# Stick-breaking attention with queries on partitions: running sums along the keys on VectorE, exponents turned on TensorE, dense products in half chunks

### What does this kernel compute?

```python
def stick_breaking_attention(q, k, v):
    ...
    def block(args):
        qblk, qi = args
        z = jnp.einsum('bhqd,bhkd->bhqk', qblk, kh).astype(jnp.float32) * scale
        strict = kidx[None, :] < qi[:, None]
        log_beta = jax.nn.log_sigmoid(z)
        log_1mb = jnp.where(strict, jax.nn.log_sigmoid(-z), 0.0)
        between = lax.cumsum(log_1mb, axis=3, reverse=True) - log_1mb
        a = jnp.exp(jnp.where(strict, log_beta + between, -jnp.inf))
        return jnp.einsum('bhqk,bhkd->bhqd', a, vh)
```

### What was edited?

The queries lie on the partitions and the keys in the columns. An item is a tile of 128 queries against up to 512 keys, the later keys first. The mask is added to the scores at once. VectorE makes the sums along the columns from the right with a scan, which begins with the value that the item before it left, and subtracts them from the scores. The exponents are transposed on TensorE (bank 6; in two rounds where an item has over two blocks), ScalarE exponentiates them on the way out of PSUM, and the value products add up over keys in bank 7, which ScalarE copies out once per 512 queries. The triangular product, the product with ones and the scaled accumulator are gone. The dense chunks of 24 products are cut into two parts of 12, at one item each; in the third unit some items have both parts, and its last three have none. The last chunk of the output projection runs after the last item's scores.

```diff
-    short = np.concatenate([np.eye(P), NEG * (i[None, :] > i[:, None]), NEG * (i[:, None] >= i[None, :])], axis=1).astype(np.float32)
+    short = np.concatenate([np.eye(P), NEG * (i[None, :] > i[:, None]), NEG * (i[None, :] >= i[:, None])], axis=1).astype(np.float32)
...
+                if part is not None and k // (KC // 2) != part:
+                    continue
...
+        SB_PARTS = {j: {s: [(c, s % 2)] for s in range(12) for c in [("qkv"[s // 4], N_DA + j + 1, s // 2 % 2)]} for j in range(2)}
+        SB_PARTS[2] = {s: [(("qkv"[n // 4], UNITS - 1, n // 2 % 2), n % 2) for n in ns]
+                       for s, ns in enumerate(((0, 1), (2, 3), (4,), (5,), (6, 7), (8,), (9,), (10,), (11,)))}
+        def sb_parts(j, s):
+            u = N_DA + j
+            parts = [(("t", u, h), None) for h in range(2)] if s == 0 and 0 < j < 3 else [(("t", u, 1), None)] if s == 0 and j == 0 else []
+            if j == 0 and s == 2:
+                parts += [(("o", u - 1, h), None) for h in range(2)]
+            if j == 3:
+                return ([(("w",) + WO_HALVES[s - 1], None)] if s > 0 else []) + ([(("ada", u, 0), None)] if s == SB_N - 1 else [])
+            parts = parts + SB_PARTS[j].get(s, [])
+            if s == (8 if j == 2 else 11):
+                parts = parts + [(("ada", u, 0), None)]
+            if j == 2 and s in (9, 10):
+                parts = parts + [(("t", u + 1, s - 9), None)]
+            return parts
...
-        SB_ITEMS = [(kb, half) for kb in range(4) for half in range(2)] + [(kb, 1) for kb in range(4, NT)]
+        SB_ITEMS = [(t, lo) for t in range(NT) for lo in (range(0, t + 1, 4))[::-1]]
...
+        def sb_rounds(g):
+            n = sb_item(g)[2]
+            return [(0, 1)] if n <= 2 else [(0,), (1,)]
...
+        def sb_scores(pe, g):
+            w, s = N_DA + g // SB_N, g % SB_N
+            t, lo, n, cols = sb_item(g)
+            if g >= 2:
+                pe.wait_ge(S("sb_e"), g - 1)
+            else:
+                pe.wait_ge(S("exp_done"), 2 * DA_N)
+            if s == 0:
+                pe.wait_ge(*chunk_done(("k", w, 1)))
+            q, k = heads(w)
+            diag = lo + n == t + 1
+            for hd in range(2):
+                r = slice(64 * hd, 64 * hd + 64)
+                m = pe.matmul(bank(2 + 2 * (g % 2) + hd)[:, :cols], q[r, t * P:(t + 1) * P], k[r, lo * P:lo * P + cols],
+                              start=True, stop=not diag)
+            if diag:
+                for hd in range(2):
+                    m = pe.matmul(bank(2 + 2 * (g % 2) + hd)[:, cols - P:cols], mask("ident"), mask("sb_mask"), start=False, stop=True)
+            m.then_inc(S("sb_z"), 1)
+        def sb_turn(pe, g, rd):
+            t, lo, n, cols = sb_item(g)
+            pe.wait_ge(S("sb_e"), g + 1)
+            if sb_turned(g, rd) > 1:
+                pe.wait_ge(S("sb_a"), sb_turned(g, rd) - 1)
+            else:
+                pe.wait_ge(S("tr_copied"), turned(DA_N - 1, 1))
+            hds = sb_rounds(g)[rd]
+            for x, hd in enumerate(hds):
+                for b in range(n):
+                    m = pe.transpose(bank(6)[:, (x * n + b) * P:(x * n + b + 1) * P], Eb[:, g % 2, hd, b * P:(b + 1) * P], cst("ident"))
+            m.then_inc(S("sb_turned"), 1)
+        def sb_values(pe, g):
+            w = N_DA + g // SB_N
+            t, lo, n, cols = sb_item(g)
+            if g % SB_N == 0:
+                pe.wait_ge(*chunk_done(("t", w, 1)))
+            pe.wait_ge(S("sb_a"), sb_turned(g, len(sb_rounds(g)) - 1))
+            last = lo == 0
+            first = lo + n == t + 1
+            if first and t % 4 == 0:
+                if g == 0:
+                    pe.wait_ge(S("o_evac"), 2 * N_DA)
+                else:
+                    pe.wait_ge(S("sb_o"), 2 * (w - N_DA) + t // 4)
+            for b in range(n):
+                for hd in range(2):
+                    m = pe.matmul(PS[64 * hd:64 * hd + 64, 7 * HALF + t % 4 * P:7 * HALF + (t % 4 + 1) * P],
+                                  values_of(w)[1][:, lo + b, 64 * hd:64 * hd + 64], AT[g % 2][:, hd, b * P:(b + 1) * P],
+                                  start=first and b == 0, stop=last and b == n - 1)
+            m.then_inc(S("sb_av"), 1)
         def sb_pe(pe, g):
             if g < SB_ALL:
-                w, s = N_DA + g // SB_N, g % SB_N
-                kb, lo, hi, diag = sb_item(g)
-                if g >= 2:
-                    pe.wait_ge(S("sb_a"), g - 1)
-                else:
-                    pe.wait_ge(S("exp_done"), 2 * DA_N)
-                if s == 0:
-                    pe.wait_ge(*chunk_done(("k", w, 1)))
-                q, k = heads(w)
-                for hd in range(2):
-                    r = slice(64 * hd, 64 * hd + 64)
-                    m = pe.matmul(bank(2 + 2 * (g % 2) + hd)[:, :hi - lo], k[r, kb * P:(kb + 1) * P], q[r, lo:hi],
-                                  start=True, stop=True)
-                m.then_inc(S("sb_z"), 1)
-                if g < 2:
-                    da_values(pe, DA_N - 2 + g)
-                for c in sb_chunks(g // SB_N, s):
-                    chunk_pe(pe, c)
-                if g == 0:
-                    da_turn(pe, DA_N - 1, turn_rounds(DA_N - 1))
-            if 1 <= g <= SB_ALL:
-                n = g - 1
-                kb, lo, hi, diag = sb_item(n)
-                pe.wait_ge(S("sb_sp"), n + 1)
-                for hd in range(2):
-                    b = bank(2 + 2 * (n % 2) + hd)
-                    m = pe.matmul(b[:, :hi - lo], cst("neg_tri"), sp[:, n % 2, hd, :hi - lo], start=False, stop=True,
-                                  skip_group_check=True)
-                    if diag:
-                        m = pe.matmul(b[:, :P], mask("ident"), mask("sb_mask"), start=False, stop=True, skip_group_check=True)
-                m.then_inc(S("sb_e"), 1)
-                if n in SB_CARRY:
-                    x = SB_CARRY.index(n)
-                    if x > 0:
-                        pe.wait_ge(S("sb_decay"), x)
-                    else:
-                        pe.wait_ge(S("o_evac"), 2 * N_DA)
-                    for hd in range(2):
-                        m = pe.matmul(PS[64 * hd:64 * hd + 64, 7 * HALF:7 * HALF + hi - lo], cst("ones")[:, 0:64],
-                                      sp[:, n % 2, hd, :hi - lo], start=True, stop=True)
-                    m.then_inc(S("sb_total"), 1)
-            if g >= 2:
-                n = g - 2
-                w = N_DA + n // SB_N
-                kb, lo, hi, diag = sb_item(n)
-                if n % SB_N == 0:
-                    pe.wait_ge(*chunk_done(("t", w, 1)))
-                if n > 0:
-                    pe.wait_ge(S("sb_acc"), n)
-                pe.wait_ge(S("sb_a"), n + 1)
-                for hd in range(2):
-                    m = pe.matmul(PS[64 * hd:64 * hd + 64, 6 * HALF:6 * HALF + hi - lo], values_of(w)[1][:, kb, 64 * hd:64 * hd + 64],
-                                  Aw[:, n % 2, hd, :hi - lo], start=True, stop=True)
-                m.then_inc(S("sb_av"), 1)
+                sb_scores(pe, g)
+            if g < 2:
+                da_values(pe, DA_N - 2 + g)
+            if 2 <= g < SB_ALL + 2:
+                sb_turn(pe, g - 2, 0)
+            if g < SB_ALL:
+                for c, part in sb_parts(*divmod(g, SB_N)):
+                    chunk_pe(pe, c, part)
+            elif g == SB_ALL:
+                chunk_pe(pe, CHUNK_ORDER[-1])
+            if g == 0:
+                da_turn(pe, DA_N - 1, turn_rounds(DA_N - 1))
+            if 3 <= g < SB_ALL + 3:
+                sb_values(pe, g - 3)
+            if 2 <= g < SB_ALL + 2 and len(sb_rounds(g - 2)) > 1:
+                sb_turn(pe, g - 2, 1)
...
+        def sb_weights(act, g, rd):
+            t, lo, n, cols = sb_item(g)
+            hds = sb_rounds(g)[rd]
+            if rd == 0 and g >= 2:
+                act.wait_ge(S("sb_av"), g - 1)
+            act.wait_ge(S("sb_turned"), sb_turned(g, rd))
+            act.activation(AT[g % 2][:, hds[0]:hds[-1] + 1, :cols], bank(6)[:, :len(hds) * cols].rearrange("p (h k) -> p h k", h=len(hds)), ACT.Exp)\
+                .then_inc(S("sb_a"), 1)
+        def sb_take_o(act, g):
+            w, t, lo = N_DA + g // SB_N, *SB_ITEMS[g % SB_N]
+            if t % 4 < 3 or lo > 0:
+                return
+            act.wait_ge(S("sb_av"), g + 1)
+            act.activation(yT[:, w, t // 4 * HALF:(t // 4 + 1) * HALF], bank(7), ACT.Copy).then_inc(S("sb_o"), 1)
...
                 act.activation(sb_cols(ab, g), sb_z(g), ACT.Abs).then_inc(S("sb_abs"), 1)
+            if 2 <= g < SB_ALL + 2:
+                sb_weights(act, g - 2, 0)
+            if g < SB_ALL:
                 act.wait_ge(S("sb_abs"), g + 1)
                 act.activation(sb_cols(ab, g), sb_cols(ab, g), ACT.Exp, scale=-1.0).then_inc(S("sb_exp"), 1)
...
-                act.activation(sb_cols(Aw, n), sb_z(n), ACT.Exp).then_inc(S("sb_a"), 1)
-                if n in SB_CARRY:
-                    if n >= 2:
```

(118 more changed lines are left out.)

21 lines of the change are left out of this document (8 added, 13 removed).

### What does the profiler show before the change?

One profiled execution on the slowest core, in us unless ns is written; L12 is line 12 of the kernel. 1 busy time (PEld: TensorE's weight loads), 2 busy tenths in 40 slices (PEclk: granted clock), 3 DMA queues, 4 the chain that ended last, 5 costly groups with the idle time before them and its releaser, 6 DMA issues.

```text
span 2441.2 us, 34782 instructions
## 1 busy us (share of the span) xinstructions
PE 2342.7 (96%) x14548; PEld 1771.8 (73%) x14548; DVE 1131.7 (46%) x1498; ACT 852.2 (35%) x1468; POOL 541.6 (22%) x244
## 2 busy tenths in 40 slices
PE   7999999999999998999999999999999999999997
PEld 4777765555578775878888888888767677778875
DVE  6776745446566244352112122122434656477554
ACT  4444455556535222142022122022333522354321
POOL 2321212111120221321212222222222122213221
PEclk9999999999999998999999999999999999999999
DMA  3211101103023010111111111112221001100022
GB/s 135 72 46 50 52 26 35 52 26 121 27 79 129 26 35 10 51 37 50 52 43 52 43 52 43 52 43 70 83 75 44 18 27 43 37 27 12 4 105 78
DMA packets 37276, 126.03 MB, mean 52 GB/s; under 512 B 3856, under 2 KB 4368, under 8 KB 36752
## 3 DMA queue, kind: packets, MB, share of 16 engines
q1 hardware_dynamic: 30864, 103.30, 13.7%
q10 hardware_dynamic: 6272, 20.69, 2.2%
HBM read 114.53 MB, written 8.91 MB: 51 GB/s over the span
## 4 chain that ended last, share of the span: by engine, by line
PE 87%; DVE 7%; ACT 4%; issue 1%; DMA 0%; ACTq 0%; DVEq 0%
PE PS L186 22%; PE PS L188 21%; PE PS L187 21%; PE PS L902 2%; PE PS L1906 2%; PE PS L887 2%; PE PS L739 1%; PE PS L762 1%; PE PS L1144 1%; PE PS L914 1%; PE PS L1121 1%; PE PS L927 1%; PE PS L320 1%; PE PS L1527 1%; DVE arena L401 1%
## 5 line engine op out<-in xcount | busy, mean ns | idle before, releaser
L186 PE MATMUL PS<-u_r,w_hi 128*128 128x512 f32 x1280 | 520.4, 407 | 8.7 <-DVE arena_r L196 3.5
L188 PE MATMUL PS<-u_r,w_lo 128*128 128x512 f32 x1280 | 505.6, 395 | 0.0
L196 POOL TENSOR_TENSOR w_lo<-w_raw,w_hi 128x1024 fp32r<-128x1024 f32 x143 | 360.8, 2523 | 587.6 <-ACT w_hi L192 581.6
L187 PE MATMUL PS<-arena_r,w_hi 128*128 128x512 f32 (+1 forms) x1152 | 439.3, 381 | 0.0
L235 POOL TENSOR_TENSOR w_hi<-w_raw,const 128x1024 fp32r<-128x1024 f32 x77 | 151.1, 1962 | 1202.3 <-PE PS L186 1050.9
L186 PEld LDWEIGHTS PS<-u_r,w_hi 128*128 128x128 f32 x1280 | 240.6, 188 | 87.9 <-issue 16.0
L188 PEld LDWEIGHTS PS<-u_r,w_lo 128*128 128x128 f32 x1280 | 240.8, 188 | 57.0
L187 PEld LDWEIGHTS PS<-arena_r,w_hi 128*128 128x128 f32 x1152 | 217.0, 188 | 43.2 <-issue 0.7
L186 PE MATMUL PS<-h_r,w_hi 128*128 128x512 f32 x512 | 210.5, 411 | 4.3 <-DVE u_r L409 4.0
L188 PE MATMUL PS<-h_r,w_lo 128*128 128x512 f32 x512 | 202.9, 396 | 0.0
L187 PE MATMUL PS<-y_r,w_hi 128*128 128x512 f32 x512 | 201.0, 393 | 0.0
(11 more groups left out here) (395 smaller groups left out, 3547.9 us busy)
## 6 DMA issues: line engine op xcount, KB each, us to landing
w_raw<-in_w SPq DMA_DIRECT2D x174, 512.0 KB, 3.6
arena<-in_w SPq DMA_DIRECT2D x10, 512.0 KB, 5.2
h<-in_xT ACTq DMA_DIRECT2D x1, 4096.0 KB, 14.3
u<-parked_stream ACTq DMA_DIRECT2D x1, 4096.0 KB, 13.0
out<-arena SPq DMA_DIRECT2D x16, 256.0 KB, 2.0
parked_stream<-h ACTq DMA_DIRECT2D x6, 512.0 KB, 2.7
h<-in_xT SPq DMA_DIRECT2D x8, 256.0 KB, 7.4
h<-in_xT ACTq DMA_DIRECT2D x8, 256.0 KB, 9.2
```

The source lines that it names most:

```text
L186: first = pe.matmul(out, a[0], b[0], start=start, stop=False)
L187: pe.matmul(out, a[0], b[1], start=False, stop=False)
L188: return first, pe.matmul(out, a[1], b[0], start=False, stop=stop)
L196: return e.tensor_tensor(out, x, hi_part.bitcast(F), ALU.subtract)
```

### What were the times without the change?

| | |
|---|---|
| median of three runs | 2451.89 us |
| profiled execution, its time | 2442.98 us |
| its span | 2441.2 us |
| TensorE busy | 2342.7 us (96%) |
| VectorE busy | 1131.7 us (46%) |
| ScalarE busy | 852.2 us (35%) |
| GpSimd busy | 541.6 us (22%) |
| mean granted TensorE clock | 0.992 |
| TensorE's share of the chain that ended last | 87% |

### What was predicted before the run?

The prediction took the stage to be bound by TensorE: -62 - 28 + 32 + 12 = -46 us of work, with 5 to 10 us of new waits and some old idle time removed, net about -41 us: 2411 us, range 2394 to 2430.

### What happened to the run time?

New time over old: 0.9861, so faster.

The changed kernel takes 2417.91 us (median of four runs, 2414.57 to 2420.63) against 2451.3 us before (median of four, 2450.37 to 2454.68): a ratio of 0.9861, 95% interval 0.9844 to 0.9878, or 33.4 us less. The profiled execution of after took 2417.01 us, its span is 2415.0 us.

The account below looks back on a forecast made before the run.

Parts of the forecast that it names:

- the new waits: Last items of the third unit, without half chunks: TensorE was expected to wait 5 to 10 us more for VectorE.
- the sum of the work: TensorE's work in the stage: -62 - 28 + 32 + 12 = -46 us.
- the triangular products: Taken off TensorE: 36 blocks of 128 columns a unit, four units, 1.72 us per 512 columns, worth 62 us.
- the products with ones: Sums taken off TensorE: 28 blocks a unit, four units, 1.01 us per 512 columns, worth 28 us.
- transposes: Added on TensorE: 288 transposes, four taking 0.44 us, so 32 us.
- dearer value products: On TensorE in 128-column pieces: 144 pairs of heads at 0.3 us, 43 us instead of 31, 12 us more.
- the half chunks: Dense products in halves over the items: take away some of the old 14 us idle; VectorE keeps up where present.
- VectorE's time for a full item: Scans and passes on VectorE: 4.9 us for a full item against some 6.3 us of TensorE.
- Bound by TensorE: The stage: TensorE busy 328.6 of 343 us, so its columns count; other engines matter only where it waits.
- The way to a slower kernel: Value products don't overlap (68 us, not 43), TensorE waits about 0.6 us an item, 30 us: 2461 us; slower 0.03.

### Why was the prediction right, and which of its steps missed?

The prediction was 2411 us, 41 us less than before, in a range of 2394 to 2430; the kernel took 2417.9 us, 33.4 us less. The mechanism was the one that it named: TensorE is busy nearly all the time, and the change takes more work off it than it puts on it. Of its terms, the new waits came out over twice as large as forecast, the clock was left out, and the sum of the work came so close by two errors that cancelled.

**TensorE's work is the main cause, and its sum was close in part by luck.** The prediction took 62 us for the triangular products and 28 us for the products with ones off TensorE, and put 32 us of transposes and 12 us of dearer value products in their place: 46 us less. Measured in the stage: 332.2 us busy before, 287.6 us after, 44.6 us less. That is the main cause of the 33.4 us. But a pair of value products takes 0.26 us and not 0.3 (37 us in all, not 43), and four transposes take 0.44 to 0.50 us (32 to 36 us in all, against 32), so by these prices the sum would be 48 to 52 us less. The measured busy time holds products that ran at a lower clock; an estimate from slices of 4 us, the busy time of each times the share of the clock that was missing, puts that at 8 us. The two errors nearly cancel.

**The waits were mis-sized.** The prediction expected 5 to 10 us of new waits, all at the end of the third unit, less some 2 us of the old idle time that the half chunks fill: about 5 us net. The net is 13.0 us (14.3 us idle before, 27.3 us after). The place was right: in 32 us there TensorE is idle for 12.3 us, in single waits of up to 4.5 us for the subtraction on VectorE, which is busy nearly without a gap with scans (2.4 us for both heads at 512 columns), two passes of 1.2 us, panel sums of 2.7 us and splits of 1.2 us. That it is VectorE's work was shown by cutting the panel sums by about 1.5 us each: the waits shrank by 1.6 and 1.4 us, and the kernel took 2413.7 us, 4.3 us less. VectorE's time for a full item, 4.9 us in the forecast, was right (1.2 + 2.4 + 1.2 us). A second place was not foreseen: at the end of the fourth unit TensorE is idle for another 4.7 us, 3.2 of it because its dense products, the adaptation sums and the last chunk of the output projection, wait for a bank that VectorE empties (an addition to h) only after scans and passes that come first in its order.

**The clock was left out.** The prediction counted every product at the price of the full clock. Behind these waits the granted clock fell from its upper level (2.4 GHz) to 0.50, the lower one (1.2 GHz), and a dense product that otherwise starts every 0.23 us started every 0.43 us. With ten products that nothing reads put into the waits the clock stayed at 1.00 there, and a stretch of 23.5 us took 21.3 us. The gain stays that small because the scores there come no earlier: VectorE sets their distance (8.6 us with and without). The kernel took 2415.4 us, 2.5 us less, but in its trace the time saved lies behind the stage, so this is no proof of a gain of the whole. The Trainium skill (TensorE: Matmul & The Clock Gate, "HAM oscillation — how this bites in real kernels") tells of DMA waits inside a kernel that let the clock fall, so that the work behind them starts cold. Here the waits are for VectorE, and the trace agrees: the granted clock was 1.00 up to 544 us, 0.74 from 544 to 548 us and 0.50 from 548 to 556 us, with a wait of 2.3 us just before 544.4 us and one of 4.2 us up to 553 us.

**The half chunks were priced too low.** The change also cuts the dense products into halves of 12, one at most items, where there had been whole chunks of 24 at some items and none at others. The prediction counted a share of the old idle time for this, some 2 us, and took it as a condition for VectorE to keep up. With whole chunks the changed kernel took 2428.7 us, 10.8 us more than with half chunks; in the kernel before, half chunks alone took it to 2444.7 us, 6.2 us less. In the traces the whole chunks cost 6.4 us of idle time and, with the same instructions, 7.9 us of busy time at a mean clock of 0.94 instead of 0.96. The waits that grew are those for VectorE's subtraction (20.6 us against 16.7), as an item without dense products has less work for TensorE than for VectorE, and those of the second round of transposes for ScalarE (7.8 us against 1.6). So of the 33.4 us about 22 come with the turned attention and 11 with the half chunks on top. The half chunks take no work off TensorE; they let more of the removed work become time.

**"Bound by TensorE" was only true of the kernel as it stood.** The prediction let removed columns count whole wherever TensorE was 96% busy. When nearly all of both sums, 90 us of products by its prices, was cut out of the kernel before, it took 2412.8 us, 38 us less, and its stage only 32.1 us less. TensorE then waited for the exponential of the item two before, 28 times and 31.9 us in all, and ran at a mean clock of 0.91, so that its busy time fell by 55.0 us only. In the changed kernel an exponent is turned two items after its scores, the bank of scores is free as soon as the subtraction has read it, and with 44.6 us less of busy time the stage is 31.6 us shorter; the same comparison gives 32.1 of 55.0 us for the cut sums. It isn't free of waits either: with each transpose made twice, 29.7 us more work made the stage 20.6 us longer. Which part the freed bank has in this and which the two items of distance was not tried apart.

**The way to a slower kernel did not come true.** It needed value products that don't overlap in short pieces and a wait in every item. The forecast put it at 2461 us. The products overlap (0.26 us a pair, where two one after the other would take 0.47), and up to 536 us, shortly before the last items of the third unit, TensorE is idle for only 9.4 of 204.4 us.

### What carries over to other kernels?

A busy share of 96% says that an engine is the limit today, not how far one can go below it: before counting removed work whole, add up the chain of an item through all engines, in the order in which each takes its work, and compare it with the time that TensorE would then need for as many items as there are buffers. When work moves from TensorE to VectorE, look for the items without dense products and for the other work that VectorE has just there; spreading the dense products as halves over the items was worth a third of this gain. Where a wait of some microseconds can't be avoided, count the first work behind it at half the clock, as it ran here behind waits of 4.2 and 4.5 us. And compare two kernels stage by stage when the rest of the program varies by as much as the effect that is looked for.

### What did the runs show of the hardware that was not expected?

A scan on VectorE and the splitting of a weight panel on GpSimd hold each other up. Two scans of 512 columns take 2.3 to 2.5 us alone, and 3.8 to 4.05 us beside GpSimd, in the changed kernel four times up to 530 us. Timeline of both engines, a pair of scans beside the split, and one alone:

```profile
528.22 4.05 DVE L1016 TENSOR_TENSOR_SCAN arena<-const,arena 128x512 f32<-128x512 f32 x2
528.65 2.54 POOL L231 TENSOR_TENSOR w_hi<-w_raw,const 128x1024 fp32r<-128x1024 f32 x1 [22.00 <-DMA w_raw<-in_w]
531.27 3.17 POOL L192 TENSOR_TENSOR w_lo<-w_raw,w_hi 128x1024 fp32r<-128x1024 f32 x1
...
540.67 2.46 DVE L1016 TENSOR_TENSOR_SCAN arena<-const,arena 128x512 f32<-128x512 f32 x2
```

The two scans of the first row by themselves (shortest, median and longest in ns, first and last start):

```profile
L1016 DVE TENSOR_TENSOR_SCAN arena<-const,arena x2: 1285/2068/2852, 528.2 to 529.4; 128x512 f32<-128x512 f32 x2
```

The times look as if each instruction waited for the one of the other engine to end and then ran at its own speed, which is 1.2 us for a scan and 1.9 and 2.4 us for the two of GpSimd: the second scan lasts from 529.4 to 532.3 us and ends 1.1 us after GpSimd's first (531.2 us), and GpSimd's second ends at 534.4 us, 2.2 us after that scan. Most of the difference between the mean of 1402 ns of one scan and the 1206 ns that had been read from another stage comes from this, 48 x 0.2 = 9 us of VectorE's time in all. The subtraction and the softplus pass, which have one operand in PSUM, kept their times beside GpSimd (1.22 us for 1024 columns at 532.3 us, 0.95 us for 768 at 533.5 us). With whole chunks in the changed kernel the scans take 8 us more than with half chunks. The Trainium skill (SBUF — State Buffer, "Who interferes with whom") says that a VectorE instruction with two inputs in SBUF contends with a GpSimd instruction that reads SBUF, and that one with at most one such input, outside the 2-port modes, does not; the scan has two, and the numbers agree.

A scan takes about twice as long per column as a pass over two operands: from 128 to 512 columns it grows from 0.40 to 1.20 us, 2.1 ns a column, and the subtraction from 256 to 1024 columns from 0.42 to 1.22 us, 1.0 ns a column. An addition of 512 columns took 0.68 us. The Trainium skill (DVE: opcode table, instruction layouts, handler registers and perf-mode slots, "6. Datapath and trigger behaviour") says that the built-in scan runs at half throughput; this agrees with the ratio of the two slopes.

Transposes of fp32 data are cheap in a row: four of 128x128 start within 0.44 to 0.50 us, though each is recorded with 0.27 us, and an ordinary fp32 product of 128 columns takes 0.23 us.
